# Hybrid streaming layer on eight cores: another order of the attention's work on TensorE, and head scores in two 64-row tiles

## The chip, the cores and the metric

The kernel runs on one Trainium2 chip, the same program on all eight NeuronCores. Core i works on tile i of the prompt (128 positions) and on running stream i (16 positions); the cores exchange nothing. The metric is the device time in microseconds of the slowest core. Engines are named as in the profile: PE is TensorE (PEld its weight loads), DVE is VectorE, ACT is ScalarE, POOL is GpSimd, SP issues the transfers.

## The reference, cut to what matters

One layer: a projection gives q, k, v, a forget value f, the input xr of a gated linear recurrence (LRU) and its gate branch yg. Eight attention heads of 64 columns run beside the recurrence; both halves are normed, joined and projected, and an MLP with squared ReLU follows.

```python
q = rms_norm(q.reshape(B, T, N_HEADS, HEAD_DIM), q_gain)
k = rms_norm(k.reshape(B, T, N_HEADS, HEAD_DIM), k_gain)
logf = jax.nn.log_sigmoid((f + b_f).astype(jnp.float32))
...
s = jnp.einsum('bqhd,bkhd->bhqk', q, k) * ATTN_SCALE
s = s + transpose(cq)[:, :, :, None] - transpose(ck)[:, :, None, :]
p = jax.nn.softmax(jnp.where(mask, s, -jnp.inf), axis=-1)
attn = jnp.einsum('bhqk,bkhd->bqhd', p, v)
...
lru_out = jax.nn.gelu(yg) * hs
mixed = jnp.concatenate([rms_norm(attn, g_ao), rms_norm(lru_out, g_lo)], axis=-1)
x = x + mixed @ w_out
x = x + jnp.square(jax.nn.relu(rms_norm(x, ln2) @ w_up)) @ w_down
```

A prompt tile has 128 queries against 1024 keys per head, a running stream 16 queries per head against 512 past and 16 new keys.

## The kernel before

Every engine has its own program, written out by hand in the order in which it runs, and the engines wait for one another through named semaphores. Until about 186 us the kernel projects and norms the keys, runs the recurrence and projects the values. The normed keys kn of a unit of 128 positions are made on DVE (`key_norm`, L969 to L977), turned by PE and kept in KT, where heads 2p and 2p+1 lie in partitions 0 to 63 and 64 to 127 of pair p. POOL multiplies the last units' keys by the key gain for the output (L541).

Then come the query products with wq, the sums of their squares per head, and the gate branch: `branch(c)` for four chunks of columns, eight fp32 products of 144 columns each with wyg, which SP loads in two transfers on one semaphore (L464). `head_queries` (L1210) on DVE writes normed queries for one head at a time into QZ, whose other 64 partitions POOL has set to zero, so that a score product of head h may run over all 128 rows of the pair's keys.

The attention is a loop over s = 0 to 8; eight steps are heads of the prompt, and the step s = 4 holds all heads of the running stream at once (`head_at`). For each step PE makes the scores into two of four PSUM banks (`scores`), DVE takes the row maximum (`softmax_top`), ACT the exponential with its sum (`softmax_exp`), DVE divides (`softmax_share`), PE turns the probabilities (`turn_probs`) into banks 4 and 5, and ACT and DVE copy a half each to pts (`turned_a`, `turned_b`). After each pair of heads PE multiplies by the values (`pair_values`, 64-column tiles, one per head of the pair), and ACT copies the result to mix (`pair_out`). Scores of a prompt head are, for each half of its 1024 keys, a bf16 product that adds the forget sums (`e_row` with `parts`), in the second half a causal mask, and the fp32 product of QZ with KT. An fp32 product shows as two PE passes in the profile.

PE's program before runs `turn_probs(s)`, then `scores(s + 2)`, then the values if a pair is complete. The LRU half is multiplied by the GELU of the branch on DVE (L1278), squared on ACT, summed on PE (`mix_sums(0)`, s = 5), rooted on ACT and DVE or POOL, and normed on POOL (L578 to L585). At s = 7 PE waits for this norm (`mix_ready`) and begins the output products with `wo` (`out_part(j, a)`, a = 0 for the LRU half, 1 for the attention half); these and the attention half's norm close the stage. The residual follows on DVE, and then the MLP, whose weights come in 32 pieces of 1 MB each that ACT and DVE split into a high and a low part; POOL splits the first two pieces during the attention.

Of the kernel before, what the change touches and what calls it, by code (L numbers as in the profile page):

```python
# [22 lines left out]
P = 128  # L23
# [63 lines left out]
def slot_of_keys(u):  # L87
    return u % 6
# [42 lines left out]
def units_read(p):  # L131
    return p + (p >= STREAM_AT // 2)

# [24 lines left out]
def streaming_step(nc, ins, outs):  # L158
# [18 lines left out]
    def sb(name, shape, dt=F32):  # L177
# [145 lines left out]
    gate_in, wq_in, wyg_in, own_in, past_in, wo_in = (sem(n) for n in (  # L323
        "gate_in", "wq_in", "wyg_in", "own_in", "past_in", "wo_in"))
    ff_in = [sem(f"ff_in{i}") for i in range(RAWS)]
    early_hi, early_lo, ff_rounded, ff_split = (sem(n) for n in ("early_hi", "early_lo", "ff_rounded", "ff_split"))
    keys_stored, stored, consts_ready, pool_step, pool_norm, dve_step, act_step = (sem(n) for n in (
        "keys_stored", "stored", "consts_ready", "pool_step", "pool_norm", "dve_step", "act_step"))
# [37 lines left out]
    def mix_sum(a):  # L366

        return psum[:, 6 + a, 0:OWN]

    q_bank = (5, 6, 0, 1)  # L370
    yg_bank = (2, 3, 4, 7)
# [24 lines left out]
    with nc.allow_non_contiguous_dma(reason="narrow columns of small arrays"), nc.Block() as block:  # L396

        @block.sync
        def _(sp):
# [63 lines left out]
            for h in range(2):  # L463
                sp.dma_start(wyg[:, 4 * h:4 * h + 4, :], ins["wyg"][:, 4 * h:4 * h + 4, :]).then_inc(wyg_in, 16)  # L464
# [34 lines left out]
        def _(pool):  # L499
# [38 lines left out]
            for u, dst in ((PT_N - 1, k_own), (PT_N, k_str)):  # L538
                r = unit_rows(u)
                pool.wait_ge(k_ready, u + 1)  # L540
                nc.gpsimd.tensor_tensor(dst[0:r, :].rearrange("p (h d) -> p h d", h=H),  # L541
                                        kn[slot_of_keys(u)][0:r, :].rearrange("p (h d) -> p h d", h=H),
                                        vecs[0:r, None, V_KROW:V_KROW + DH].to_broadcast([r, H, DH]), ALU.mult).then_inc(k_gained, 1)
                pool.wait_ge(k_gained, u - PT_N + 2)
# [29 lines left out]

            root, square, t = m_rs[:, 0, :], m_ms[:, 0, :], m_t[:, 0, :]
            norm = Chain(pool, pool_norm)
            pool.wait_ge(mix_rs, 1)
            norm.link(nc.gpsimd.tensor_tensor(t, root, root, ALU.mult))  # L578
            norm.link(nc.gpsimd.tensor_tensor(t, t, square, ALU.mult))
            norm.link(nc.gpsimd.tensor_scalar(t, t, -0.5, 1.5, ALU.mult, ALU.add))  # L580
            norm.link(nc.gpsimd.tensor_tensor(root, root, t, ALU.mult))
            pool.wait_ge(lru_mixed, 1)
            for c in range(LC):
                norm.link(nc.gpsimd.tensor_tensor(mix_n[:, LC + c, :], mix[:, LC + c, :], root, ALU.mult))
                nc.gpsimd.tensor_scalar(mix_n[:, LC + c, :], mix_n[:, LC + c, :], param[:, c, R_GLO:R_GLO + 1], None,  # L585
                                        ALU.mult).then_inc(mix_ready, 1)

        @block.scalar
        def _(act):
# [249 lines left out]
            softmax_exp(1)  # L839
            for s in range(H + 1):  # L840
                turned_a(s)
                if s + 2 <= H:
                    softmax_exp(s + 2)
                if s in (1, 3, 6):
                    pair_out(s // 2 if s < STREAM_AT else s // 2 - 1)
                if s == 3:
                    act.wait_ge(lru_mixed, 1)
                    nc.scalar.activation(mix_sq[:, LC:, :], mix[:, LC:, :], ACT.Square).then_inc(mix_squared, 1)
                if s == STREAM_AT:
                    stream_out()  # L850
                if s == 5:
                    middle_root(0)
                if s == 6:
                    act.wait_ge(pv_read, PAIRS)
                    nc.scalar.activation(mix_sq[:, 0:3, :], mix[:, 0:3, :], ACT.Square)
# [43 lines left out]
        def _(dve):  # L899
# [69 lines left out]
            def key_norm(u):  # L969
# [3 lines left out]
                if u >= 6:  # L973
                    dve.wait_ge(kt_done, u - 5)
                nc.vector.scalar_tensor_tensor(kn[slot_of_keys(u)][0:r, :].rearrange("p (h d) -> p h d", h=H),
                                               psum[0:r, key_bank(u), :].rearrange("p (h d) -> p h d", h=H), rs_tok[0:r, u:u + 1],
                                               rs8[0:r, u % 2, :, None].to_broadcast([r, H, DH]), ALU.mult, ALU.mult).then_inc(k_ready, 1)  # L977
# [230 lines left out]
            dve.wait_ge(q_zeroed, 1)  # L1208

            def head_queries(first):  # L1210
                for h in range(first, first + H // 2):
                    p, r = h // 2, head_rows(h % 2)
                    nc.vector.scalar_tensor_tensor(QZ[r, h, :], q_n[r, p, 0:P], gqk[r, 0:1], q_rs[r, p, 0:P], ALU.mult,
                                                   ALU.mult).then_inc(q_ready, 1)
# [40 lines left out]
            def mix_mean(a):  # L1255
                dve.wait_ge(mix_summed, a + 1)
                nc.vector.tensor_scalar(m_ms[:, a, :], mix_sum(a), 1.0 / LW, EPS, ALU.mult,
                                        ALU.add).then_inc(mix_ms, 1)

            def mix_norm():  # L1260

                dve.wait_ge(mix_rs, 2)
                invert_root(m_rs[:, 1, :], m_ms[:, 1, :], m_t[:, 1, :])
                for c in range(LC):
                    nc.vector.scalar_tensor_tensor(mix_n[:, c, :], mix[:, c, :], param[:, c, R_GAO:R_GAO + 1], m_rs[:, 1, :],
# [3 lines left out]
            head_queries(H // 2)  # L1269
# [3 lines left out]
            for s in range(H + 1):  # L1273
                turned_b(s)
                if s == 2:
# [10 lines left out]
            mix_norm()  # L1286
# [69 lines left out]
        def _(pe):  # L1356
# [224 lines left out]
            pe.wait_ge(wyg_in, 32)  # L1581

            def branch(c):
                if c < 3:
                    pe.wait_ge(v_read, (4, 8, 9)[c])
                else:
                    pe.wait_ge(gate_read, 2 * G * LC)
                own_product(yg_bank[c], wyg, c, xl_own).then_inc(yg_done, 1)

            def scores(s):  # L1590
# [10 lines left out]
                pe.wait_ge(*((q_ready, h + 1) if h < H else (qs_ready, H)))  # L1601
# [17 lines left out]
            def turn_probs(s):  # L1619
                h = head_at(s)  # L1620
                pe.wait_ge(p_ready, s + 1)
                if s == 0:
                    pe.wait_ge(yg_read, 3)
# [10 lines left out]
            def pair_values(p):  # L1634
# [5 lines left out]
                elif p == 1:  # L1640
                    pe.wait_ge(yg_read, LC)
                elif p == 2:
                    pe.wait_ge(pv_read, 2)
                else:
                    pe.wait_ge(mix_ms, 1)
# [20 lines left out]
            def mix_sums(a):  # L1666
                pe.wait_ge(mix_squared, a + 1)
                pe.wait_ge(pv_read, (3, PAIRS + 1)[a])
# [198 lines left out]
```

## Time and profile before

| | us |
|---|---|
| median of 3 runs | 382.15 (380.22 to 399.56) |
| profiled execution, its own time | 382.73 |
| its span, first to last instruction (core 1, the slowest) | 380.9 |
| spans of the eight cores | 375.5 to 380.9 |
| PE busy | 358.6 (94%) |
| DVE busy | 275.8 (72%) |
| ACT busy | 201.4 (53%) |
| POOL busy | 68.6 (18%) |

Busy shares are means over stages with different limits: the attention is the stretch from about 203 to 272 us, and what bounds it is read from the chain of work that ended last and from the engines' instructions in order of time in that stretch.

### The profile page before, as it was taken

Reading aid. Unit: us, or ns where it says so; the run is one execution under the profiler, and the core shown is the slowest. Engines: PE = TensorE matmul, PEld = TensorE weight load, DVE = VectorE, ACT = ScalarE, POOL = GpSimd, SP = SyncE. Lnnn points to the kernel's source line nnn. Section 1 sums busy time; section 2 is a strip of 40 time slices with the busy share of each in tenths; the row PEclk is TensorE's granted clock in tenths of the full one; section 3 lists DMA queues with packets and bytes.
Section 4 is the critical chain, followed back from the end, with each engine's and each line's share of the span. In section 5 each row is a group of like instructions: output and inputs, shape, how many; then the busy total and the mean of one; then the engine's idle time right before and its main releaser. Section 6 shows DMA issues by size and latency. Waiting matters only on the chain.

```text
span 380.9 us, 6356 instructions; the slowest of 8 cores (375.5 to 380.9 us)
## 1 busy us (share of the span) xinstructions
PE 358.6 (94%) x2572; PEld 312.1 (82%) x2572; DVE 275.8 (72%) x435; ACT 201.4 (53%) x291; POOL 68.6 (18%) x79
## 2 busy tenths in 40 slices
PE   0999999999999999999979899879999999999996
PEld 0788886799999878888777567579999899999995
DVE  2798065649999188199688756706869999999993
ACT  4972123524474284575562634405558888876631
POOL 1000286548500000000101169520000000000000
PEclk9999999999999999999999999989999999999999
DMA  7993023202300320000299943300289999999911
GB/s 171 313 305 87 0 58 104 76 2 59 84 16 2 132 104 14 0 2 1 82 281 334 332 172 112 112 0 4 109 258 304 349 337 331 349 335 337 372 47 31
DMA packets 14207, 58.24 MB, mean 153 GB/s; under 512 B 2617, under 2 KB 4153, under 8 KB 8930
## 3 DMA queue, kind: packets, MB, share of 16 engines
q1 hardware_dynamic: 14178, 57.84, 46.5%
q8 instruction: 20, 0.33, 0.4%
q14 instruction: 9, 0.07, 0.1%
HBM read 56.64 MB, written 1.20 MB: 152 GB/s over the span
## 4 chain that ended last, share of the span: by engine, by line
PE 80%; DMA 9%; DVE 4%; ACT 3%; issue 2%; SPq 1%; ACTq 0%
PE psum L1359 14%; PE psum L1729 13%; PE psum L1360 13%; PE psum L1361 13%; PE psum L1735 6%; DMA ff_raw<-in_wu 5%; PE psum L1678 4%; DMA wyg<-in_wyg 3%; PE psum L1608 3%; PE psum L1629 2%; PE psum L1648 2%; PE psum L1367 2%; PE psum L1565 2%; DMA raw<-in_wk 1%; PE psum L1615 1%
## 5 line engine op out<-in xcount | busy, mean ns | idle before, releaser
L1290 DVE TENSOR_TENSOR ff_lo<-ff_raw,ff_hi 128x2048 bf16<-128x2048 f32 x30 | 68.1, 2286 | 5.2 <-ACT ff_hi L832 5.2
L832 ACT CAST ff_hi<-ff_raw 128x2048 fp32r<-128x2048 f32 x30 | 56.9, 1904 | 15.2 <-DMA ff_raw<-in_wd 8.2
L1359 PE MATMUL psum<-wa_hi,x_hi 128*128 128x512 f32 x128 | 52.0, 406 | 8.7 <-DVE wa_lo L905 8.7
L1360 PE MATMUL psum<-wa_lo,x_hi 128*128 128x512 f32 x128 | 51.5, 402 | 0.0
L1361 PE MATMUL psum<-wa_hi,x_lo 128*128 128x512 f32 x128 | 51.2, 400 | 0.0
L1729 PE MATMUL psum<-u_s,ff_hi 128*128 128x288 f32 x256 | 39.3, 302 | 0.2 <-DVE u_t L1323 0.2
L1729 PE MATMUL psum<-h_s,ff_hi 128*128 128x288 f32 x256 | 38.3, 301 | 1.1 <-DVE u_t L1323 0.6
L1729 PEld LDWEIGHTS psum<-h_s,ff_hi 128*128 128x128 f32 x256 | 34.5, 188 | 2.7 <-DVE u_t L1323 2.1
L1359 PEld LDWEIGHTS psum<-wa_hi,x_hi 128*128 128x128 f32 x128 | 24.8, 193 | 14.2 <-issue 8.7
L1729 PEld LDWEIGHTS psum<-u_s,ff_hi 128*128 128x128 f32 x256 | 34.7, 188 | 0.4 <-issue 0.4
L1359 PE MATMUL psum<-x_hi,wb_hi 128*128 128x352 f32 (+1 forms) x96 | 31.6, 329 | 0.0
L1361 PE MATMUL psum<-x_hi,wb_lo 128*128 128x352 f32 (+1 forms) x96 | 30.8, 321 | 0.0
L1360 PE MATMUL psum<-x_lo,wb_hi 128*128 128x352 f32 (+1 forms) x96 | 30.8, 321 | 0.0
L1361 PEld LDWEIGHTS psum<-wa_hi,x_lo 128*128 128x128 f32 x128 | 24.7, 193 | 5.9
L1360 PEld LDWEIGHTS psum<-wa_lo,x_hi 128*128 128x128 f32 x128 | 24.8, 193 | 5.2
L800 ACT ACTIVATE probs<-psum,neg_top 128x1024 f32<-128x1024 f32 (+1 forms) x9 | 9.6, 1069 | 26.6 <-DVE neg_top L1231 26.6
L1678 PE MATMUL psum<-mix_n,wo 128*128 128x144 f32 x128 | 17.4, 296 | 4.0 <-issue 4.0
L1678 PEld LDWEIGHTS psum<-mix_n,wo 128*128 128x128 f32 x128 | 16.8, 198 | 4.3 <-issue 4.3
L1735 PE MATMUL psum<-u_b,ff_lo 128*128 128x144 bf16 x256 | 19.8, 227 | 0.0
L1735 PE MATMUL psum<-h_b,ff_lo 128*128 128x144 bf16 x256 | 18.8, 227 | 0.0
L1062 DVE SCALAR_TENSOR_TENSOR ti<-ti,xc 128x1044 f32<-128x1044 f32 x4 | 5.0, 1247 | 18.9 <-ACT ti L707 18.8
L1359 PEld LDWEIGHTS psum<-x_hi,wb_hi 128*128 128x128 f32 x96 | 18.1, 188 | 0.1
(261 smaller groups left out, 718.4 us busy)
## 6 DMA issues: line engine op xcount, KB each, us to landing
ff_raw<-in_wu SPq DMA_DIRECT2D x16, 1024.0 KB, 15.2
ff_raw<-in_wd SPq DMA_DIRECT2D x16, 1024.0 KB, 12.6
wo<-in_wo SPq DMA_DIRECT2D x4, 1024.0 KB, 22.4
x_raw<-in_xt SPq DMA_DIRECT2D x7, 520.0 KB, 10.6
raw<-in_wk SPq DMA_DIRECT2D x8, 256.0 KB, 8.7
raw<-in_wxr SPq DMA_DIRECT2D x8, 256.0 KB, 2.8
raw<-in_wv SPq DMA_DIRECT2D x8, 256.0 KB, 2.6
wq<-in_wq SPq DMA_DIRECT2D x1, 2048.0 KB, 8.8
```

What stands on the lines that cost most here:

```text
L800: nc.scalar.activation(probs[:, b, 0:w], psum[:, 2 * b:2 * b + 2, :].rearrange("p a n -> p (a n)")[:, 0:w], ACT.Exp, bias=neg_top[:, b:b + ...
L832: nc.scalar.copy(ff_hi[i % 4][:], ff_raw[raw_slot(i)][:]).then_inc(ff_rounded, 1)
L1290: nc.vector.tensor_tensor(ff_lo[i % 4][:], ff_raw[raw_slot(i)][:], ff_hi[i % 4][:].bitcast(F32), ALU.subtract).then_inc(ff_split, 1)
L1359: nc.tensor.matmul(out, hi, r_hi, start=first, stop=False)
L1360: nc.tensor.matmul(out, hi, r_lo, start=False, stop=False)
L1361: return nc.tensor.matmul(out, lo, r_hi, start=False, stop=end)
L1367: last = nc.tensor.matmul(psum[0:STR_ROWS, bank, :], x_str[:, k, :], w[:, k, :], start=k == 0 and w is wa_hi, stop=k == KC - 1 and w is wa_lo)
L1565: last = nc.tensor.matmul(psum[:, bank, 0:OWN], w[:, k, chunk(c)], x[:, k, :], start=k == 0, stop=k == KC - 1)
L1608: last = nc.tensor.matmul(psum[:, b + i, :], QZ[:, h, :], KT[:, h // 2, n], start=False, stop=True)
L1678: last = nc.tensor.matmul(psum[:, j, 0:OWN], wo[:, half + c, chunk(j)], mix_n[:, half + c, :], start=a == 0 and c == 0, stop=a == 1 and c ...
L1729: nc.tensor.matmul(psum[:, bank, 0:2 * OWN], ff_hi[s][:, at(k, m)], parts_in[k].rearrange("p a n -> p (a n)"), start=first and k == 0, sto ...
L1735: last = nc.tensor.matmul(psum[:, bank, 0:OWN], ff_lo[s][:, at(k, m)], whole[k], start=False, stop=end and k == len(whole) - 1)
```

## The change

PE's loop makes `scores(s + 2)` first, then the values of the pair that the previous steps completed, then `turn_probs(s)`. The loops of ACT and DVE are put in the matching order. Root and norm of the LRU half go from POOL to DVE, amid the heads, and `mix_sums(0)` goes from s = 5 to s = 3; both output products that stood at s = 7 and behind the loop come at s = 8 ahead of the last transposes. The scores of a head become four fp32 products of 256 keys: those of the first 512 keys run in one half of PE's rows, those of the second 512 in the other half. For that the queries are written into both halves of QZ, and the keys of units 4 to 7 are normed with the two heads of each pair exchanged (`crossed`), which POOL's output of the own keys undoes. Three branches take wyg as it comes, in four transfers with a semaphore each.

```diff
+def crossed(u):
+    return 4 <= u < PT_N
+def by_pair(x):
+    return x.rearrange("p (a b d) -> p a b d", a=PAIRS, b=2)
...
-            for h in range(2):
-                sp.dma_start(wyg[:, 4 * h:4 * h + 4, :], ins["wyg"][:, 4 * h:4 * h + 4, :]).then_inc(wyg_in, 16)
+            for h in range(4):
+                sp.dma_start(wyg[:, 2 * h:2 * h + 2, :], ins["wyg"][:, 2 * h:2 * h + 2, :]).then_inc(wyg_in[h], 16)
...
-            nc.gpsimd.memset(QZ[:], 0.0)
-            pool.wait_ge(q_ready, H // 2 + 1)
+            pool.wait_ge(q_ready, 2)
...
-            softmax_exp(1)
             for s in range(H + 1):
-                turned_a(s)
-                if s + 2 <= H:
-                    softmax_exp(s + 2)
-                if s in (1, 3, 6):
-                    pair_out(s // 2 if s < STREAM_AT else s // 2 - 1)
+                if s < H:
+                    softmax_exp(s + 1)
+                if s == 4:
+                    middle_root(0)
+                if s in (2, 4, 7):
+                    pair_out(s // 2 - 1)
...
+                turned_a(s)
...
+                    for hp in range(2):
+                        last = nc.vector.scalar_tensor_tensor(by_pair(kn[slot_of_keys(u)][:])[:, :, 1 - hp, :],
+                                                              by_pair(psum[:, key_bank(u), :])[:, :, hp, :], rs_tok[:, u:u + 1],
+                                                              rs8[:, u % 2, hp::2, None].to_broadcast([P, PAIRS, DH]), ALU.mult, ALU.mult)
...
+            def head_queries(half):
+                p = slice(2 * half, 2 * half + 2)
+                for hp in range(2):
+                    r = head_rows(hp)
+                    for to in (r, head_rows(1 - hp)):
+                        last = nc.vector.scalar_tensor_tensor(QZ[to].rearrange("q (a b) n -> q a b n", b=2)[:, p, hp, :],
+                                                              q_n[r, p, 0:P], gqk[r, 0:1], q_rs[r, p, 0:P], ALU.mult, ALU.mult)
+                last.then_inc(q_ready, 1)
...
             for s in range(H + 1):
+                if s not in (0, 7):
+                    softmax_share(s)
+                if s == 6:
+                    softmax_share(7)
+                if s + 2 <= H:
+                    softmax_top(s + 2)
                 turned_b(s)
-                if s == 2:
+                if s == 1:
                     dve.wait_ge(yg_gelu, 1)
                     nc.vector.tensor_tensor(mix[:, LC:, :], gy[:], h_own[:], ALU.mult).then_inc(lru_mixed, 1)
-                if s < H:
-                    softmax_share(s + 1)
-                if s + 2 <= H:
-                    softmax_top(s + 2)
+                if s == 3:
+                    mix_mean(0)
+                if s == 4:
+                    mix_root(0)
                 if s == 5:
-                    mix_mean(0)
+                    mix_norm(0)
...
+                    for at in range(0, SPAN, SPAN // 2):
+                        for i in range(2):
+                            r = head_rows((h + i) % 2)
+                            nc.tensor.matmul(psum[:, b + i, at:at + SPAN // 2], QZ[r, h, :],
+                                             KT[r, h // 2, i * SPAN + at:i * SPAN + at + SPAN // 2],
+                                             start=at == 0, stop=False, skip_group_check=True)
+                    nc.tensor.matmul(psum[:, b + 1, SPAN - P:], ident_b[:], cmask[:], start=False, stop=False, skip_group_check=True)
                     for i in range(2):
-                        n = slice(i * SPAN, (i + 1) * SPAN)
-                        nc.tensor.matmul(psum[:, b + i, :], e_row[:, h, :], parts[:, n], start=True, stop=False)
-                        if i == 1:
-                            nc.tensor.matmul(psum[:, b + i, SPAN - P:], ident_b[:], cmask[:], start=False, stop=False)
-                        last = nc.tensor.matmul(psum[:, b + i, :], QZ[:, h, :], KT[:, h // 2, n], start=False, stop=True)
+                        last = nc.tensor.matmul(psum[:, b + i, :], e_row[:, h, :], parts[:, i * SPAN:(i + 1) * SPAN],
+                                                start=False, stop=True, skip_group_check=True)
...
+                for q in range(4):
+                    pe.wait_ge(wyg_in[q], 16)
+                    for c in range(3):
+                        for k in (2 * q, 2 * q + 1):
+                            last = nc.tensor.matmul(psum[:, yg_bank[c], 0:OWN], wyg[:, k, chunk(c)], xl_own[:, k, :],
+                                                    start=k == 0, stop=k == KC - 1)
...
             for s in range(H + 1):
-                turn_probs(s)
                 if s + 2 <= H:
                     scores(s + 2)
-                if s in (1, 3, 6):
-                    pair_values(s // 2 if s < STREAM_AT else s // 2 - 1)
-                if s == STREAM_AT:
+                if s in (2, 4, 7):
+                    pair_values(s // 2 - 1)
+                if s == 3:
+                    mix_sums(0)
+                if s == STREAM_AT + 1:
                     stream_values()
-                if s == 5:
-                    mix_sums(0)
-                if s == 7:
+                if s == H:
                     pe.wait_ge(wo_in, 64)
                     pe.wait_ge(mix_ready, LC)
                     pe.wait_ge(s_exp, H)
                     out_part(2, 0)
-
-            out_part(3, 0)
+                    out_part(3, 0)
+                turn_probs(s)
```

## Rows read from the trace of the kernel before

**Rows 1.** Chain that ended last, end of attention: start us, us, what

```profile
246.08 3.96 issue
250.04 1.95 PE psum L1678 x8
251.99 1.71 PE psum L1629 x8
...
259.82 11.78 PE psum L1678 x96
...
272.81 2.21 DVE ff_lo L1290
...
278.37 18.35 DMA ff_raw<-in_wu
```

**Rows 2.** PE in order of time, one head: start us, us, line, out<-in

```profile
215.26 0.38 PE L1605 MATMUL psum<-parts,e_row 128*128 128x512 bf16 x1
215.47 1.02 PE L1608 MATMUL psum<-KT,QZ 128*128 128x512 f32 x2
216.33 0.38 PE L1605 MATMUL psum<-parts,e_row 128*128 128x512 bf16 x1
216.55 0.22 PE L1607 MATMUL psum<-cmask,ident_b 128*128 128x128 bf16 x1
216.60 1.08 PE L1608 MATMUL psum<-KT,QZ 128*128 128x512 f32 x2
217.61 1.97 PE L1648 MATMUL psum<-pts,V 128*64 128x128 f32 x32
219.51 1.09 PE L1629 MATMUL psum<-ident,probs 128*128 128x128 f32 x8
220.44 0.38 PE L1611 MATMUL psum<-parts,e_str 128*128 128x512 bf16 x1
```

**Rows 3.** POOL in order of time: the LRU half's last norm operation

```profile
249.30 0.64 POOL L585 TENSOR_SCALAR mix_n<-mix_n,param 128x144 f32<-128x144 f32 x1
```

**Rows 4.** Stretches: us, busy PE, PEld, DVE, ACT, POOL, granted clock, DMA, GB/s

```profile
212.00:214.00 2.00, 1.07 (x4) 0.24 (x2) 0.96 (x3) 1.75 (x4) 0.00 (x0) 1.00 0.99 299
...
251.00:252.00 1.00, 1.00 (x7) 0.99 (x5) 0.00 (x0) 0.00 (x0) 0.00 (x0) 0.50 0.00 0
```

**Rows 5.** DVE in order of time: key norms, queries, one head, LRU norm

```profile
74.27 0.69 DVE L965 TENSOR_REDUCE ss<-sqk 128x8 f32<-128x512 f32 x1 [0.63 <-ACT sqk L622]
...
198.98 0.46 DVE L1182 TENSOR_TENSOR q_t<-q_rs 128x288 f32<-128x288 f32 x1 [0.37 <-ACT q_rs L775]
...
200.81 1.49 DVE L1213 SCALAR_TENSOR_TENSOR QZ<-q_n,gqk,q_rs 64x128 f32<-64x128 f32 x4
...
205.62 1.23 DVE L1227 TENSOR_REDUCE top<-psum 128x1 f32<-128x1024 f32 x1 [0.74 <-PE psum L1608]
...
213.52 0.75 DVE L1238 TENSOR_SCALAR probs<-probs,rden 128x1024 f32<-128x1024 f32 x1
...
215.51 0.68 DVE L1251 COPY pts<-psum 128x512 f32<-128x512 f32 x1
...
237.62 1.58 DVE L1238 TENSOR_SCALAR probs<-probs,rden 128x1024 f32<-128x1024 f32 x1
...
262.21 1.21 DVE L1265 SCALAR_TENSOR_TENSOR mix_n<-mix,param,m_rs 128x144 f32<-128x144 f32 x4
```

**Rows 6.** PE in order of time: branches, first scores, the stream's small products

```profile
197.18 6.15 PE L1565 MATMUL psum<-xl_own,wyg 128*128 128x144 f32 x48 [1.50 <-DMA wyg<-in_wyg]
203.16 0.38 PE L1605 MATMUL psum<-parts,e_row 128*128 128x512 bf16 x1
...
221.65 0.29 PE L1616 MATMUL psum<-kts_new,QS 128*128 128x16 f32 x2
221.79 1.10 PE L1615 MATMUL psum<-pk,QS 128*128 128x512 f32 x2
```

**Rows 7.** ACT in order of time: the second exponential

```profile
212.08 1.11 ACT L800 ACTIVATE probs<-psum,neg_top 128x1024 f32<-128x1024 f32 x1
213.10 0.19 ACT L800 ACTIVATION_READ_ACCUMULATOR probs<-psum,neg_top 128x1 f32 x1
```

More of the change, by code:

```diff
@@ L573, in _ @@
                                             ALU.subtract).then_inc(early_lo, 1)
[L575 to L586, printed above, removed]
         @block.scalar
@@ L1207, in _ @@
             dve.wait_ge(q_pow, 1)
[L1208 to L1214, printed above, removed]
+            def head_queries(half):
+                p = slice(2 * half, 2 * half + 2)
+                for hp in range(2):
+                    r = head_rows(hp)
[3 more added lines that the diff above has]
+                last.then_inc(q_ready, 1)
             invert_root(q_rs[:, 0:2, :], q_sq[:, 0:2, :], q_t[:, 0:2, :])
@@ L1256, in mix_mean, with mix_root, mix_norm @@
                 dve.wait_ge(mix_summed, a + 1)
[L1257 removed]
+                nc.vector.tensor_scalar(m_ms[:, a, :], mix_sum(), 1.0 / LW, EPS, ALU.mult,
                                         ALU.add).then_inc(mix_ms, 1)
[L1260 to L1263 removed]
+            def mix_root(a):
+                dve.wait_ge(mix_rs, a + 1)
+                invert_root(m_rs[:, a, :], m_ms[:, a, :], m_t[:, a, :])
+            def mix_norm(a):
+                half, g = ((slice(LC, KC), R_GLO), (slice(0, LC), R_GAO))[a]
                 for c in range(LC):
[L1265 removed]
+                    at = half.start + c
+                    nc.vector.scalar_tensor_tensor(mix_n[:, at, :], mix[:, at, :], param[:, c, g:g + 1], m_rs[:, a, :],
                                                    ALU.mult, ALU.mult).then_inc(mix_ready, 1)
             softmax_top(0)
[L1269 removed]
+            head_queries(1)
             branch_in(3)
@@ L1580, in _ @@
             last.then_inc(q_summed, 1)
[L1581 to L1588, printed above, removed]
             def scores(s):
@@ L1667, in mix_sums @@
                 pe.wait_ge(mix_squared, a + 1)
-                pe.wait_ge(pv_read, (3, PAIRS + 1)[a])
+                pe.wait_ge(*((yg_read, LC), (pv_read, PAIRS))[a])
                 half = (LC, 0)[a]
                 for c in range(LC):
-                    last = nc.tensor.matmul(mix_sum(a), ones[:], mix_sq[:, half + c, :], start=c == 0, stop=c == LC - 1)
+                    last = nc.tensor.matmul(mix_sum(), ones[:], mix_sq[:, half + c, :], start=c == 0, stop=c == LC - 1)
                 last.then_inc(mix_summed, 1)
@@ L1680, in out_part, with three_branches @@
                 return last
-            for c in range(3):
-                branch(c)
+            def three_branches():
+                for c in range(3):
+                    pe.wait_ge(*((v_read, 4), (v_read, 8), (gate_read, 2 * G * LC))[c])
+                for q in range(4):
+                    pe.wait_ge(wyg_in[q], 16)
+                    for c in range(3):
+                        for k in (2 * q, 2 * q + 1):
+                            last = nc.tensor.matmul(psum[:, yg_bank[c], 0:OWN], wyg[:, k, chunk(c)], xl_own[:, k, :],
+                                                    start=k == 0, stop=k == KC - 1)
+                        if q == 3:
+                            last.then_inc(yg_done, 1)
+            three_branches()
             scores(0)
-            branch(3)
+            pe.wait_ge(v_read, UNITS)
+            own_product(yg_bank[3], wyg, 3, xl_own).then_inc(yg_done, 1)
             scores(1)
             for s in range(H + 1):
-                turn_probs(s)
                 if s + 2 <= H:
                     scores(s + 2)
-                if s in (1, 3, 6):
-                    pair_values(s // 2 if s < STREAM_AT else s // 2 - 1)
-                if s == STREAM_AT:
+                if s in (2, 4, 7):
+                    pair_values(s // 2 - 1)
+                if s == 3:
+                    mix_sums(0)
+                if s == STREAM_AT + 1:
                     stream_values()
-                if s == 5:
-                    mix_sums(0)
-                if s == 7:
+                if s == H:
                     pe.wait_ge(wo_in, 64)
```

51 lines of the change are left out of this document (26 added, 25 removed).

## The prediction

> **What bounds the kernel now.** I read the chain of work that ended last first, then the waits of PE, then PE, DVE, ACT and POOL in order of time from 186 to 276 us, and last the granted clock by stretches. Up to 186 us and again from 300 us on the chain is PE almost without a break, and the change puts no work there except a split of four key norms. What is left is the attention, whose last output product ends at 259.82 + 11.78 = 271.60 [rows 1]. The reader should see three things in it.
>
> First, heads are bound by PE: one head's scores hold it from 215.26 to 217.61, the products behind them 1.90, the transposes 219.51 to 220.44 [rows 2]; the eight heads' scores take 2.26 to 2.36, say 2.3. Second, PE stands still for 3.96 us in front of the first output product [rows 1], which waits for POOL's norm of the LRU half; its last multiplication ends at 249.94 [rows 3]. Third, that stop costs more than itself: the granted clock is 0.50 at 251 to 252 us [rows 4], which is the lower level (1.2 GHz), and the eight products and eight transposes behind the stop take 1.95 and 1.71 [rows 1] where 11.78 / 12 = 0.98 and 0.93 would do: 1.75 us more. A stop of 1.26 us at 213 us left the clock at 1.00 [rows 4].
>
> Everything after the attention hangs on its end: the last DVE piece after the residual (272.81) frees the SP queue, whose transfer (18.35 us) opens the MLP's chain [rows 1]. So a gain G in the attention moves the whole tail by G. SP's two extra issues for wyg sit ahead of transfers that are needed some 40 us later; nothing waits for them.
>
> **The parts.** *Norm amid heads.* DVE takes over the LRU half's root (4 operations) and norm (4 operations, 1.21 together [rows 5]) at s=4 and 5; POOL's chain goes. The output products of s=8 then find their input ready. Gone: 3.96 + 1.75 = 5.7 us. The old 1.26 us stop is taken out too and the new stops are put in below.
>
> *Scores.* Each fp32 score product is two passes of 512 columns: 0.86 us for the pair (215.47 to 216.33) [rows 2]. The new form is four products of 256 columns by two passes, so eight passes of 0.21, alternating between rows 0 to 63 and 64 to 127. No row shows 64-row tiles. The nearest rows are the value products, two 64-column tiles that alternate in the same way: 32 passes of 128 columns in 1.90 us, 59 ns each, where the transposes of 128 columns take 0.93 / 8 = 116 [rows 2]. So tiles do run at once there. Taken over, eight passes take four slots and one for the offset, 5 x 0.21 = 1.07; the mask and the two forget-row products 0.05 + 0.43 as before; 0.15 for switching tiles, as the pair ahead of the 64-column tiles takes 1.01 to the next start (216.60 to 217.61) and not 0.86 [rows 2]. Together 1.70. Bounds: 1.45 (no offset, no switching out) and 2.4 (tiles in turn: 8 x 0.21 + 0.5 + 0.2). I take 1.70, as the value products are the nearest thing: 0.6 saved, 8 x 0.6 = 4.8 us.
>
> A tile's own weight load need not show: two loads of 128 columns with 16-column products between them take 0.14 (221.65 to 221.79), 0.07 each [rows 6], against a slot of 0.21. The Trainium skill (TensorE: Matmul & The Clock Gate, Part 3: Packing small matmuls) says that weight loads overlap running matmuls only when the row group differs. In the full-array scores here both passes have the same rows and still follow each other without a load's gap. By the rule each tile's four passes would bear 4 x 0.07, the scores would be 2.0 and the gain 4 x 0.3 = 1.2 us less.
>
> *Queries.* The eight 64x128 DVE operations (1.49 for four) become eight of 64x256 [rows 5]. 144 to 288 columns is 0.30 to 0.46 [rows 5], so 128 more are worth 0.13: 2.0 for four, 0.5 more per half (bounds 0 and 0.6). The zeroing of QZ is no loss: it was long done.
>
> *Branches in quarters.* PE waits 1.50 us for wyg before 197.18 [rows 6]. Quarters let it start at once, and it is done near 201.6. But the first scores then wait for the queries on DVE: 200.81 + 2.0 = 202.9, where they began at 203.16 [rows 6]. Most of that gain ends at DVE: 0.26 us is left.
>
> *The start of the heads.* DVE's first top waited 0.74 [rows 5]; that wait goes, 0.5 comes for the queries: 0.24 earlier. Then the second half's queries add 0.5, so the fourth branch's copy, the GELU with its two table loads and the second exponential, which runs from 212.08 to 213.29 now [rows 7], come 0.26 later: 213.5. PE has by then done scores 0, 1, 2 (5.1), the fourth branch (16 passes of 6.15 / 48 [rows 6], 2.05) and the first transposes (1.09), from 202.9 to 211.1: a stop of 2.4 us, in place of 1.26.
>
> *The new order.* With scores ahead, PE is busy from 213.5 on through s=5 (each share has its end before PE wants it, by 0.1 at s=3, over 0.5 elsewhere, though three shares pay POOL's company: 1.58 in place of 0.75 [rows 5]). Then DVE is late twice. After the transposes of s=5 start at t, their copy begins at t + 1.1 and takes 0.6, the four norms 1.15, the share 1.0: t + 3.85. PE has 0.93 + 1.7 of work: with its tail, a stop of 1.1. Transposes of s=6 start; DVE still owes share 7 (0.85), top 8 (1.35) and the copy (0.7) before the values can run: a stop of 1.65. New stops: 2.4 + 1.1 + 1.65 = 5.15, say 5.2.
>
> *Keys.* Four norms of 128x512 become two half-width operations each: one more fixed part, some 0.15 (0.30 for 144 columns against 0.46 for 288 [rows 5]). Behind them DVE stands idle, 0.63 at the nearest [rows 5]; PE is on its products. Nothing, or 0.1 if the cover is thinner. POOL's key outputs likewise.
>
> **Sum.** 1.26 + 3.96 + 1.75 (old stops and the slow clock) + 4.8 (scores) + 0.26 (start) - 5.2 (new stops) = 6.9 us. Against the profiled run's own 382.73: 375.8; the median of the runs is 0.6 below that run, so 375.2. Of the saved 4.8 only heads 3, 5, 6 and 7 move the end; the others go into the stops. So 0.1 us in the scores is worth 0.4.
>
> **Rivals.**
> 1. *Tiles in turn* (2.4 per head): 4 x 0.7 = 2.8 less, 378.0. Against it: the value products. For it: no row has tiles by rows. 0.13.
> 2. *Clock falls in a new stop.* The stop of 2.4, and 1.1 + 1.65 with only transposes between, lie between the 1.26 that left the clock up and the 3.96 that did not. Price 1.75 for one, 3.5 for two: 376.9 to 378.7. 0.20.
> 3. *A tile's loads show*, 0.07 ahead of each of its four passes: 0.3 per head on four heads, 376.4. Against it: the full-array passes that follow each other without a gap. 0.07. This is what the Trainium skill's rule above would make of it.
> 4. *DVE is later still*: root and norm, run while POOL splits the first MLP pieces, wait as the shares do, 0.8 apiece. The root has 0.6 of slack; two such waits more are 1.0 to 2.0: 376.2 to 377.2. 0.10.
> 5. *Slower*: the clock falls in the stop at 211 and stays at the lower level while heads alternate 64-row tiles. Each us of PE work then costs one more. It cancels the gain at 6.9 us of such work; over all heads to s=7, some 24 us, it gives 382.1 + 17 = 399. For it: nothing but that the level fell once here; against it: it was back three products later, though PE waited for nothing more. 0.05.
> 6. The forecast, 0.45. Its own range: scores 1.45 give 374.2, queries at their old price 374.2, both 373.2; the keys' 0.1 and queries at 0.6 each give 375.5.
>
> **Range and chances.** The cases without rival 5 end at 373.2 and 378.7; 0.3 to 0.4 more on either side is for the spread of the runs: 372.8 to 379.0. About 2% (7.6 us, to 374.5) is what a measurement of this kernel tells from no change. Faster than that is somewhat over half of the forecast's 0.45, since its own range reaches further down than up, and 0.05 for a third stop that turns out smaller: 0.30. Rivals 1 to 4 and the rest of the forecast are within: 0.65. Slower: 0.05.
>
> **What would show it.** Scores of a head 1.7 on PE, eight passes overlapping in pairs; no wait of PE for an output product; clock 1.00 from 203 to 265; stops of about 2.4, 1.1 and 1.65 us, the first ended by ACT's second exponential, the others by DVE; output products ending near 264.7. Wrong if the passes follow each other singly, if the clock shows 0.50 after one of these stops, or if DVE and not PE is the chain through s=2 to 5.

## The result, and the profile after

The changed kernel takes 378.7 us (median) where the kernel before, run beside it, takes 382.45: a ratio of 0.9893, 95% interval 0.9862 to 0.9923. Times and ratios, here and below, leave out the executions in which the cores of a die ran throughout at a lower clock than in the others. That is a gain of 3.7 us by the medians and 4.1 by the ratio, where 6.9 were forecast; 378.7 lies 3.5 above the forecast and 0.3 below the upper end of the range. The profiled execution took 379.23 us by its own time (382.73 before). Of its page, the span and the granted clock in 40 slices:

```profile
span 377.4 us, 6423 instructions; the slowest of 8 cores (372.0 to 377.4 us)
...
PEclk9999999999999999999999789899999999999999
```

Three slices of the attention have a lower clock, two from 208 to 226 us and one from 236 to 245. PE of the slowest core, core 3, in order of time (start us, us, engine, line; in brackets the idle time before and what ended it):

```profile
202.75 1.13 PE L1612 MATMUL psum<-KT,QZ 64*128 64x256 f32 x8 [1.40 <-DVE QZ L1215]
...
206.36 1.14 PE L1612 MATMUL psum<-KT,QZ 64*128 64x256 f32 x8
207.43 0.23 PE L1615 MATMUL psum<-cmask,ident_b 128*128 128x128 bf16 x1
...
208.02 1.13 PE L1612 MATMUL psum<-KT,QZ 64*128 64x256 f32 x8
...
213.30 2.08 PE L1612 MATMUL psum<-KT,QZ 64*128 64x256 f32 x8 [2.54 <-ACT probs L796]
...
216.24 1.91 PE L1639 MATMUL psum<-ident,probs 128*128 128x128 f32 x8
...
220.06 1.11 PE L1625 MATMUL psum<-pk,QS 128*128 128x512 f32 x2
...
239.36 1.42 PE L1639 MATMUL psum<-ident,probs 128*128 128x128 f32 x8 [1.02 <-DVE probs L1241]
240.71 2.08 PE L1612 MATMUL psum<-KT,QZ 64*128 64x256 f32 x8
...
243.54 1.09 PE L1639 MATMUL psum<-ident,probs 128*128 128x128 f32 x8
...
246.37 1.97 PE L1656 MATMUL psum<-pts,V 128*64 128x128 f32 x32 [1.73 <-issue]
...
249.19 1.02 PE L1686 MATMUL psum<-mix_n,wo 128*128 128x144 f32 x7
...
257.07 11.92 PE L1686 MATMUL psum<-mix_n,wo 128*128 128x144 f32 x96
```

What answers to the rows of before: a head's scores take 206.36 to 208.02, 1.66, where [rows 2] have 2.35. The eight passes take 1.07 (206.36 to 207.43). The 3.96 us stop ahead of the first output product [rows 1] is gone. Three stops stand in the attention: 2.54, 1.02 and 1.73. Their sum, 5.29, is near the 5.15 of the forecast by luck: the 1.02 stands ahead of the transposes of s = 5, where none was forecast, and ahead of those of s = 6, where 1.1 was, there is none. The last output product ends at 257.07 + 11.92 = 268.99, against 271.60 [rows 1] and a forecast of 264.7. So 4.3 us are to be found between 202 and 257.

The same core by stretches (busy us of PE, PEld, DVE, ACT, POOL, then the granted clock, DMA share, GB/s):

```profile
214.00:216.00 2.00, 2.00 (x11) 0.99 (x8) 0.29 (x1) 0.83 (x2) 0.00 (x0) 0.50 0.96 280
...
240.00:242.00 2.00, 2.00 (x11) 1.50 (x10) 1.77 (x6) 1.18 (x2) 0.00 (x0) 0.50 0.71 283
```

The clock is at its lower level (0.50, 1.2 GHz) behind the first stop and behind the second. On core 0 the first stop was as long and the clock stayed up; PE there, in order of time:

```profile
212.56 1.13 PE L1612 MATMUL psum<-KT,QZ 64*128 64x256 f32 x8 [2.54 <-ACT probs L796]
...
216.35 1.10 PE L1625 MATMUL psum<-pk,QS 128*128 128x512 f32 x2
```

From the end of the stop to the stream's second key product core 3 takes 6.76 (213.30 to 220.06) and core 0 3.79 (212.56 to 216.35): the fall costs 3.0 us. Core 1, where the lower clock lasted less long, takes 5.40, 1.6 more than core 0. Behind the second stop, transposes and scores take 239.36 to 243.54, 4.18 in place of 0.93 + 1.66: 1.6 us more work of PE, but hardly more of the path, since DVE's share for the next transposes ends at 243.48 only (below). Two cores of `e11_first_fill` on which the clock never fell (0 and 3) take 6.74 from the transposes of s = 5 to the values of s = 7; core 3 here takes 7.01, so this fall is worth 0.3, and the rest of it stands in place of the stop that was forecast at s = 6.

So core 3's 4.3 are 3.0 of the first fall, 1.02 of the stop ahead of s = 5, and 0.7 up to the values of s = 7 (7.01 where the forecast's terms give 0.93 + 1.7 + 1.1 + 0.93 + 1.65 = 6.31), less 0.4 by which other steps came out better. On the six cores other than 3 and 6 the last output product ends at 265.2 to 266.0, each with the clock down for some 3 to 6 us behind its second stop.

The second stop has a reason on DVE. DVE and POOL of core 3, in order of time:

```profile
234.38 0.66 DVE L1183 TENSOR_TENSOR m_t<-m_rs 128x144 f32<-128x144 f32 x1
235.07 0.60 DVE L1184 TENSOR_TENSOR m_t<-m_t,m_ms 128x144 f32<-128x144 f32 x1
235.71 1.24 DVE L1185 TENSOR_SCALAR m_t<-m_t 128x144 f32<-128x144 f32 x1
236.98 0.59 DVE L1186 TENSOR_TENSOR m_rs<-m_rs,m_t 128x144 f32<-128x144 f32 x1
...
237.81 1.50 DVE L1241 TENSOR_SCALAR probs<-probs,rden 128x1024 f32<-128x1024 f32 x1
...
242.73 0.75 DVE L1241 TENSOR_SCALAR probs<-probs,rden 128x1024 f32<-128x1024 f32 x1
```

```profile
235.59 1.27 POOL L581 TENSOR_TENSOR ff_lo<-ff_raw,ff_hi 128x512 bf16<-128x512 f32 x1
...
237.49 1.26 POOL L581 TENSOR_TENSOR ff_lo<-ff_raw,ff_hi 128x512 bf16<-128x512 f32 x1
```

The root's third operation, a TENSOR_SCALAR of 144 columns, takes 1.24: it starts 0.12 behind POOL's subtraction (235.59, 1.27 long) and ends 0.09 after it. The share at 237.81 takes 1.50 beside the next subtraction, the one at 242.73, with POOL done, 0.75. Core 6 went another way to nearly the same end (span 377.2): its clock stayed up at 213, but there the four norms met POOL. Its DVE, and its PE:

```profile
236.81 2.58 DVE L1273 SCALAR_TENSOR_TENSOR mix_n<-mix,param,m_rs 128x144 f32<-128x144 f32 x4
```

```profile
240.31 1.33 PE L1639 MATMUL psum<-ident,probs 128*128 128x128 f32 x8 [2.54 <-DVE probs L1241]
243.14 3.68 PE L1656 MATMUL psum<-pts,V 128*64 128x128 f32 x32 [1.49 <-ACT pts L810]
```

2.58 where the other half's four norms took 1.21 [rows 5]; a stop of 2.54 behind it; and a clock fall behind that (the values take 3.68, on core 3 1.97). On this core, with no fall at 213, stops alone sum to 7.2 (2.54, 0.66, 2.54 and 1.49).

### The profile page after: what moved, and what is told of

It is laid out like the page before. It is cut to its first block and busy times, and to the rows that moved or that the text cites. A ratio compares the mean times of both kernels' runs of the same rounds, so it can differ in the third digit from the quotient of the medians.

```text
span 377.4 us, 6423 instructions; the slowest of 8 cores (372.0 to 377.4 us)
## 1 busy us (share of the span) xinstructions
PE 356.0 (94%) x2604; PEld 312.4 (83%) x2604; DVE 279.5 (74%) x447; ACT 201.7 (53%) x291; POOL 60.9 (16%) x68
## 5 line engine op out<-in xcount | busy, mean ns | idle before, releaser
L1375 PEld LDWEIGHTS psum<-x_lo,wb_hi 128*128 128x128 f32 x96 | 18.1, 188 | 0.0
L1376 PEld LDWEIGHTS psum<-x_hi,wb_lo 128*128 128x128 f32 x96 | 18.0, 188 | 0.0
L1755 PEld LDWEIGHTS psum<-u_b,ff_lo 128*128 128x128 bf16 x256 | 15.8, 98 | 1.6
```

The costliest lines, as they stand in the source:

```text
L1375: nc.tensor.matmul(out, hi, r_lo, start=False, stop=False)
L1376: return nc.tensor.matmul(out, lo, r_hi, start=False, stop=end)
L1755: last = nc.tensor.matmul(psum[:, bank, 0:OWN], ff_lo[s][:, at(k, m)], whole[k], start=False, stop=end and k == len(whole) - 1)
```

## The experiments

The theory after this reading (A): what is missing are the clock falls, and DVE's root and norm beside POOL, whose stops bring most of them. The rivals: DVE as a whole is too late whatever its order; the end is set behind the attention; the 64-row tiles gave less than they seem to.

**The tiles without the new order** (`e5_tiles_only`): the kernel before with keys, queries and scores of the change alone.

```diff
+                    for at in range(0, SPAN, SPAN // 2):
+                        for i in range(2):
+                            r = head_rows((h + i) % 2)
+                            nc.tensor.matmul(psum[:, b + i, at:at + SPAN // 2], QZ[r, h, :],
+                                             KT[r, h // 2, i * SPAN + at:i * SPAN + at + SPAN // 2],
+                                             start=at == 0, stop=False, skip_group_check=True)
...
-                        last = nc.tensor.matmul(psum[:, b + i, :], QZ[:, h, :], KT[:, h // 2, n], start=False, stop=True)
```

> The kernel before with the scores in two 64-row tiles (with the keys' and queries' layout that they need), and the old order and the norm on POOL. Theory (the order carries the larger part, the tiles matter where heads are bound by PE): a head's scores 1.6 in place of 2.3, but PE then waits for the shares, the stop of 4 us ahead of the first output product and the slow clock behind it stay; 1 to 3.5 us less than before: ratio 0.991 to 0.997. Rival (the tiles carry all): ratio 0.988 or less.

Ratio 1.003 (1.0011 to 1.0048): nothing gained, so both the theory and its rival missed. PE of its slowest core:

```profile
210.68 1.09 PE L1651 MATMUL psum<-ident,probs 128*128 128x128 f32 x8 [0.98 <-DVE probs L1256]
...
215.37 1.09 PE L1651 MATMUL psum<-ident,probs 128*128 128x128 f32 x8 [1.94 <-DVE probs L1256]
...
249.38 2.26 PE L1700 MATMUL psum<-mix_n,wo 128*128 128x144 f32 x8 [4.23 <-issue]
```

What the scores save comes back as waits for DVE's shares in the first heads (0.98 and 1.94), and POOL's norm sets the first output product as before (4.23 against 3.96 [rows 1]). The tiles alone, under the old order, gain nothing.

**The order without overlapping tiles** (`e2_same_rows`): the changed kernel with both halves of a head's keys in the same 64 rows. The second half's keys are then those of the pair's other head, so its scores are not the reference's; the work has the same size.

```diff
-                            r = head_rows((h + i) % 2)
+                            r = head_rows(h % 2)
```

> The changed kernel with both halves of a head's keys multiplied in the same 64 rows, so that two tiles can't run at once; the second half of each head's scores uses the wrong head's keys, nothing else differs. Theory (tiles of different rows overlap in pairs): the eight passes take 1.7 us in place of 1.06, a head's scores 2.2 to 2.3; four heads on the path cost 2.6 us more, but the first stop of PE shrinks from 2.5 to about 0.6 and the clock stays up there, which gives 2.8 back on the cores that had fallen: ratio 0.988 to 0.996. Rival (the tiles do not overlap in time, a pass is just shorter): passes still 1.06, ratio 0.989.

Ratio 0.9981 (0.9947 to 1.0014). PE of its slowest core: eight passes one after the other take 1.99 where two tiles take 1.13, and heads follow at 2.51. The theory had 1.7 for the passes and a ratio of 0.988 to 0.996; both came out higher.

```profile
206.29 1.99 PE L1612 MATMUL psum<-KT,QZ 64*128 64x256 f32 x8
208.21 0.23 PE L1615 MATMUL psum<-cmask,ident_b 128*128 128x128 bf16 x1
...
208.80 1.99 PE L1612 MATMUL psum<-KT,QZ 64*128 64x256 f32 x8
```

So the tiles do overlap, and without that the change gains nothing that these runs show: 0.9% less than with it. A part of the 0.9% is the clock: on the two slowest cores (4 and 5, spans 380.6 and 381.3) it was at 0.50 from 239 to 251 us, behind a stop of under 0.5 ahead of s = 5, while the others end at 374.7 to 378.9. The gain of the change is in neither part by itself.

**No clock falls** (`e1_fill`): the changed kernel with bf16 products of 512 columns that nobody reads, in PE's stops: 9 ahead of the scores of s = 3, 3 ahead of the transposes of s = 5 and of s = 6, 6 ahead of the values of s = 7. **The first stop alone** (`e11_first_fill`): only the nine, as the cut below shows them.

```diff
+            def fill(n, bank):
+                for i in range(n):
+                    nc.tensor.matmul(psum[:, bank, :], e_row[:, i % H, :], parts[:, 0:SPAN], start=True, stop=True)
...
             for s in range(H + 1):
+                if s == 1:
+                    fill(9, 6)
```

> The changed kernel with bf16 products of 512 columns (0.215 us each) whose result nobody reads, put on PE into its stops: 9 ahead of the scores of head 3, 3 ahead of the transposes of s=5 and of s=6, 6 ahead of the values at s=7. Theory (the shortfall against the forecast is mostly the lower clock after the first stop): the granted clock stays at 1.00 from 204 to 272 us on every core, the slowest core gets some 2.8 us back, ratio to the kernel before 0.982. Rival (the clock is a side show, the shortfall is DVE's lateness or the cores' transfers): the ratio stays at 0.989.

> The changed kernel with the nine unread bf16 products ahead of the scores of s = 3, and DVE's order left as it is. Theory A (the clock fall of the first stop is the smaller part of the loss, DVE beside POOL the larger): the first stop is 0.6 us with the clock at 1.00 behind it on every core, the stops ahead of the transposes of s = 5 and 6 stay at 0.7 to 2.5 us with falls there; cores that ended at 377 end up to 2.8 us earlier; 376.5 to 379 us. Theory D (the falls are all of the loss, and the first brings the others on): no fall later either; 373 to 375 us.

Ratios 0.987 (0.9846 to 0.9894) and 0.9876 (0.9839 to 0.9914): both the same as the changed kernel within the intervals, though the clock stays at 1.00 behind the first stop on all eight cores of both; the 0.982 of the theory for `e1_fill` lies outside its interval. PE and DVE of a slow core of `e11_first_fill` (core 4, span 375.7) show what then sets the end:

```profile
240.09 1.76 PE L1639 MATMUL psum<-ident,probs 128*128 128x128 f32 x8 [2.55 <-DVE probs L1241]
242.91 3.68 PE L1656 MATMUL psum<-pts,V 128*64 128x128 f32 x32 [1.07 <-ACT pts L810]
```

```profile
236.58 2.58 DVE L1273 SCALAR_TENSOR_TENSOR mix_n<-mix,param,m_rs 128x144 f32<-128x144 f32 x4
```

Theory D falls: taking the first fall away leaves the later ones. The first fall costs up to 3.0 us on its own core, but the time is that of the slowest core, and other cores are as slow by the norm beside POOL (on core 0 of `e1_fill` the four norms took 3.59 and the stop behind them 2.91). Falls are not all of it: on core 7 of `e1_fill` the clock stayed at 1.00, the four norms took 2.58 and the stop behind them 1.90, and the span is 375.3 where the quickest core has 370.0.

**POOL later** (`e3_pool_late`): POOL's early split of the first MLP pieces waits until the eighth exponential, so that root and norm run alone.

```diff
             pool.wait_ge(yg_done, LC)
+            pool.wait_ge(s_exp, 8)
```

> The changed kernel with POOL's split of the first two MLP pieces held back until the exponential of s=7, behind DVE's root, norm and shares. Theory (DVE waits for POOL in the root and the shares of s=4 and 5): the root's four operations fall from 3.1 us to 1.3, the share of s=5 from 1.50 to 0.75, the stop of PE ahead of the transposes of s=5 (0.7 to 2.5 us by core) goes, and the clock's fall there with it; 1 to 2.5 us less at the end of the attention, if the later pieces still come in time; ratio 0.984. If pieces 2 and 3 then come late, the MLP gives it back: ratio 0.989 or above with PE waiting at 270 us. Rival (that stop comes from the order of DVE's work alone): stop and ratio unchanged.

Ratio 0.990 (0.9865 to 0.9935), no gain. DVE of its slowest core, and PE:

```profile
233.53 0.29 DVE L1184 TENSOR_TENSOR m_t<-m_rs 128x144 f32<-128x144 f32 x1
...
234.47 0.31 DVE L1187 TENSOR_TENSOR m_rs<-m_rs,m_t 128x144 f32<-128x144 f32 x1
...
239.16 1.19 DVE L1274 SCALAR_TENSOR_TENSOR mix_n<-mix,param,m_rs 128x144 f32<-128x144 f32 x4
...
240.46 1.18 DVE L1242 TENSOR_SCALAR probs<-probs,rden 128x1024 f32<-128x1024 f32 x1
...
241.75 1.57 DVE L1242 TENSOR_SCALAR probs<-probs,rden 128x1024 f32<-128x1024 f32 x1
```

```profile
241.70 1.09 PE L1640 MATMUL psum<-ident,probs 128*128 128x128 f32 x8 [1.53 <-DVE probs L1242]
...
245.35 3.16 PE L1657 MATMUL psum<-pts,V 128*64 128x128 f32 x32 [2.55 <-issue]
```

That POOL's company is what makes the root late is shown: without it the same root is 1.25 from 233.53 to 234.78, with it 3.19 (234.38 to 237.57 above), and the stop ahead of s = 5 is under 0.5 on every core. But the price only moved: POOL now splits beside the shares of s = 6 and 7 (1.18 and 1.57, 0.75 alone [rows 5]), and the third stop grows from 1.73 to 2.55.

**DVE's order** (`e4_dve_order`, repeated as `e12_order_again`; the first has one time to compare, 374.68, and no interval): root and norm go to s = 7, where POOL has done its split, and the last head's share goes behind the copy of s = 6.

```diff
-                if s == 6:
-                    softmax_share(7)
                 if s + 2 <= H:
                     softmax_top(s + 2)
+                if s == 7:
+                    mix_root(0)
+                    mix_norm(0)
                 turned_b(s)
+                if s == 6:
+                    softmax_share(7)
...
-                if s == 4:
-                    mix_root(0)
-                if s == 5:
-                    mix_norm(0)
```

> Edit to the changed kernel: on DVE the root and the norm of the first four mixer chunks move from s = 4 and 5 to s = 7, behind POOL's early split, and the share of the last head goes behind the copy of s = 6. Theory A (the second stop is DVE's root or norm held up beside POOL, as in the 3.1 us of four short operations on the slowest core): the stops ahead of the transposes of s = 5 and 6 shrink from 0.7 to 2.5 us to below 0.5, the clock stays at 1.00 between 230 and 244 us, the stop ahead of the values of s = 7 falls below 1 us; cores without a fall at the first stop end their output products near 263.5, the others near 266.5; 376 to 378 us. Theory B (DVE as a whole is too slow there, whatever its order): stops of the same sum come at s = 7 and 8, and the time stays within 0.3% of the changed kernel, 379.

> The new DVE order alone, as in the run before, for an interval. Theory A: 374 to 376 us, a ratio of 0.975 to 0.985 to the kernel before, one per cent below the changed kernel, with falls only at the first stop, on some cores. Theory B (the one run seen was lucky): 378 to 380 us, 0.99.

374.35 us, ratio 0.9773 (0.974 to 0.9807): 1.2% less than the changed kernel by the two ratios. Core 0 of `e12_order_again`, its slowest, DVE and PE:

```profile
241.18 0.30 DVE L1183 TENSOR_TENSOR m_t<-m_rs 128x144 f32<-128x144 f32 x1
...
242.12 0.31 DVE L1186 TENSOR_TENSOR m_rs<-m_rs,m_t 128x144 f32<-128x144 f32 x1
242.47 1.21 DVE L1273 SCALAR_TENSOR_TENSOR mix_n<-mix,param,m_rs 128x144 f32<-128x144 f32 x4
```

```profile
211.63 1.14 PE L1611 MATMUL psum<-KT,QZ 64*128 64x256 f32 x8 [2.56 <-ACT probs L796]
...
240.51 1.97 PE L1655 MATMUL psum<-pts,V 128*64 128x128 f32 x32 [0.92 <-ACT pts L810]
...
243.77 2.20 PE L1685 MATMUL psum<-mix_n,wo 128*128 128x144 f32 x16 [0.28 <-issue]
```

No stop ahead of the transposes of s = 5 on this core, one of at most 1.06 ahead of s = 6 on four others, and the third down from 1.73 to 0.92. On no core is the clock below 1.00 between 222 and 258 us. Output products end between 261.9 and 263.6 on all cores, where the changed kernel had 265.2 to 269.0. The first stop is still there, 2.54 to 2.56, and the clock falls behind it on two cores. So theory A holds: with DVE's root, norm and share 7 moved, the second stop and the falls behind it are gone, and the time with them. The edit moves the three at once, and no run tells what each is worth. Its gain, 8.7 us by the ratio, is also more than the 6.9 that had been forecast, as it takes away stops that the forecast had counted: the 1.1 ahead of s = 6 (under 0.5 on four cores) and 0.7 of the 1.65 ahead of the values.

**The head of attention** (`e9_front`), and **both** (`e10_front_order`): the fourth branch and GELU go ahead of the first scores and exponential, the queries' second half behind the first two maxima and the first share. **Both stops** (`e7_order_fill`): the new DVE order and the nine unread products. The cut shows PE and DVE; ACT's part (GELU and its table loads ahead of the first exponential) and POOL's (the stream's queries sooner) are left out.

```diff
-            scores(0)
             pe.wait_ge(v_read, UNITS)
             own_product(yg_bank[3], wyg, 3, xl_own).then_inc(yg_done, 1)
+            scores(0)
...
+            branch_in(3)
             softmax_top(0)
-            head_queries(1)
-            branch_in(3)
-            softmax_share(0)
             softmax_top(1)
+            softmax_share(0)
+            head_queries(1)
```

> Only the head of attention is changed against the changed kernel: the fourth branch goes ahead of the first scores on PE, GELU and its two table loads ahead of the first exponential on ACT, DVE takes the first two maxima and the first share ahead of the second half of the queries, and POOL makes the running stream's queries from the second root on. Theory A (the first stop is ACT's second exponential behind GELU's table loads): the 2.5 us stop ahead of the scores of s = 3 goes (below 0.8), a stop of 1 to 2 us ahead of the transposes of s = 1 is left, the first scores start 0.7 us later and the streaming scores 1.5 to 2.5 us earlier; no clock fall at 213; the later stops beside POOL stay: 376 to 378 us. Theory B (another engine is as late there): the stop only moves by one step, streaming scores within 0.5 us of before the edit, 379 us.

> Both edits, the new head of attention and the new DVE order, with no unread products. Theory A (attention alone sets the end): output products end at 262 to 263.5 us on every core, no stop of 1 us but the one ahead of s = 1, 370 to 373 us in all. Theory C (the up products give back what their late pieces cost): attention ends as early, but the stretch from the last output product to the end is 108 to 110 us on the slowest core, 373 to 376 us in all.

> The same new DVE order, and nine bf16 products of 512 columns that nobody reads on PE ahead of the scores of s = 3, which fill the first stop. Theory A (the loss against the forecast is clock falls alone): no fall on any core from 205 to 264 us, every core ends its output products at 262.5 to 264.5, and the slowest core ends 106.5 us later, 370 to 371 us of span, 372 to 373 us in all. Theory C (a part of what attention gains is given back in the up products, whose fifth piece lands late: 109 us from the last output product to the end on such a core of the run with fills, 106.5 on the others): spans of 371 to 374 us, 374 to 376 us in all.

Ratios 0.9887 (0.9839 to 0.9934), 0.9766 (0.972 to 0.9811) and 0.9794 (0.9755 to 0.9833): each agrees with the same kernel without its edit at the first stop. In `e9_front` the 2.54 goes, but PE then waits 2.05 for the first exponential, ahead of the scores of s = 2, and on five cores 1.40 for a share. As its theory B had it, the stop moved. `e10_front_order` has the lowest median of all (373.59), not to be told from `e12_order_again`. Its attention ends at 262.0 to 262.6 on every core, as theory A had it, yet the spans are 369.0 to 371.4: theory C's longer stretch behind the attention (106.9 to 108.9 us) is there, but no longer than before the change. By its time, 375.1, `e7_order_fill` too lies where theory C had it.

## Why the prediction was right or wrong

*Scores: right.* 1.66 against 1.70, two tiles overlapping. Rival 1 (2.4) and rival 3 (a load of 0.07 showing ahead of each pass) fall: eight passes in 1.07 leave no room for four loads of 0.07. The Trainium skill (TensorE: Matmul & The Clock Gate, Part 3: Packing small matmuls) has weight loads overlap where the row group differs, as between the two tiles; the trace agrees. In the run with one row group a pass took 0.24 (206.29 to 208.21 for eight), 0.03 above the slot of 0.21 and not 0.07: there the rule's gap shows at less than half of a load.

*Queries and start: right.* 1.97 for four (2.0), first scores at 202.75 (202.9), after a wait for the queries. The output products' wait is gone and the first stop's end is right (213.30 for 213.5; 2.54 for 2.4, ended by ACT's second exponential).

*Clock behind the first stop: wrong.* "What would show it" asked for 1.00 from 203 to 265. Rival 2 had the mechanism, with a chance of 0.20 and 1.75 us a fall; the first fall cost core 3 3.0 and core 1 1.6, the second cost core 3 0.3. The price was taken from a fall with 16 products behind it, and on core 3 scores, transposes and the stream's products stood behind it. But `e11_first_fill` shows that this fall is not what kept the whole kernel from the forecast.

*The second and third stop: wrong in the term that counted.* The sum took the root as done in time, with 0.6 of slack, and the four norms as 1.15; so it had PE busy through s = 5. Beside POOL the root took 3.19 and the norms up to 2.58 (3.59 in a run with fills). The prediction's rows had this: a share 1.58 in place of 0.75 [rows 5]. It charged POOL's company to three shares and not to root and norm, which stand in the same stretch; that was rival 4, with 0.10. Its "two such waits" were too few: the root has four operations, and on core 3 each was late. What came of it is the 1.02 ahead of s = 5 on core 3, and 2.54 ahead of s = 6 on core 6; the stop ahead of the values, 1.73 for 1.65, was right. The Trainium skill (SBUF — State Buffer, section "SBUF: two separate sides") says that DVE and GpSimd share a port pair as an exclusive lock, which the one that starts first holds for its whole instruction, and that a DVE operation with two SBUF inputs or in a 2-port mode has to have. The trace agrees: maxima, which read PSUM, take 1.21 to 1.23 beside POOL as without it, while the root's 0.23 operation took 1.24, to just behind the end of POOL's 1.27.

*One rival at a time: wrong.* Rivals 2 and 4 were priced as if only one could come true. Rival 4's longer stop is what brings rival 2's fall, on core 6 in so many rows (2.58, 2.54, 3.68). In the profiled executions the attention's end is 4.3 later than forecast, of which the stretch behind it gave 0.9 back: 3.4 off the 6.9. The range held the time all the same, at its upper end: rival 2 with two falls stood at 378.7. That the two agree is luck, as the falls cost 3.0 and 0.3 on core 3, with DVE's lateness beside them, and core 6 got as far with one fall and longer stops.

*The stretch behind the attention: right.* From the end of the last output product to the end of the span the mean over the eight cores is 108.0 us in both kernels; on the slowest core 109.3 became 108.4. A gain in the attention moves the whole tail, give or take 1 us.

*Rival 5* (clock low through the heads) did not come in this kernel.

## What to carry to other kernels

Before moving work from POOL to DVE, look at what POOL does in the stretch where it lands, and price the DVE operations there that read SBUF with it: beside POOL's subtractions of 1.27 the root's four were 0.3 to 1.0 us longer each, a share 0.75. If the work has slack, put it behind POOL's last instruction (the order of which that was a part was worth 1.2% here). Price a stop together with the clock fall that it may bring, and a fall only by what PE does not lose to a later wait anyway. And on eight cores the slowest sets the time: mending one core's loss shows nothing while another core is as late for another reason.

## What the runs showed of the hardware

The clock fell behind a very short stop. PE of core 2 of the changed kernel, and its stretch:

```profile
232.18 2.04 PE L1669 MATMUL psum<-pts,pv 128*64 128x16 f32 x64
234.15 0.64 PE L1669 MATMUL psum<-pts,v_str 16*64 16x16 f32 x16
235.45 1.84 PE L1639 MATMUL psum<-ident,probs 128*128 128x128 f32 x8 [0.66 <-DVE probs L1241]
```

```profile
236.00:238.00 2.00, 2.00 (x11) 1.58 (x11) 1.35 (x4) 0.68 (x2) 0.00 (x0) 0.50 0.68 270
```

0.66 us of idle behind 80 products of 16 columns, and the lower level. So it was on seven of the eight cores, behind stops of 0.66 to 1.02; on core 6 the clock stayed up behind the same 0.66. The stop is not even needed: on cores 2 and 5 of `e3_pool_late` and core 2 of `e10_front_order` the transposes follow the same 80 products with no stop, and the clock fell there too (0.50 from 235 and 234 us on). In `e12_order_again`, where scores of 256 and 512 columns stand ahead of the stop at s = 6, none of four cores fell behind 0.63 to 1.06; and the 2.54 us stop at 213, behind scores and transposes of 128 columns, left the clock up on six of the eight cores. In `e9_front` the lower clock held for 12 us on three cores, with short stops between; core 0 by stretches:

```profile
234.00:238.00 4.00, 3.99 (x17) 2.78 (x18) 3.23 (x6) 1.69 (x3) 3.30 (x4) 0.50 0.02 4
238.00:242.00 4.00, 2.60 (x9) 1.57 (x8) 3.89 (x9) 0.62 (x2) 0.00 (x0) 0.50 0.78 254
242.00:246.00 4.00, 3.80 (x33) 3.50 (x34) 0.10 (x1) 1.15 (x3) 0.00 (x0) 0.50 0.02 8
```

Which cores fall behind one and the same stop stays open; no run here tells.
